# Eight-core hybrid decoder layer: decay rows moved ahead of the weight splits, and the 64-row merge spread over two quarters of the array

**Trace summary.** How to read it: one execution, slowest core, us unless ns; L and a number is a source line. 1 busy time by engine, 2 the same in 40 slices (tenths; PEclk the granted TensorE clock), 3 DMA queues, 4 the chain that set the end, 5 groups by cost and what they waited for, 6 DMA issues and landing times.

```text
span 875.5 us, 19724 instructions; the slowest of 8 cores (869.0 to 875.5 us)
## 1 busy us (share of the span) xinstructions
PE 815.5 (93%) x7180; PEld 688.2 (79%) x7180; DVE 587.7 (67%) x950; ACT 461.0 (53%) x784; POOL 47.3 (5%) x64
## 2 busy tenths in 40 slices
PE   5988999898989899898899999999998999799996
PEld 4877788787878788787678899877786987688884
DVE  4447666665767567576648376678857863878777
ACT  4343535345353535445342555477767564666664
POOL 1011110202020010202000000000000000000000
PEclk9898999999999999999999988899998889888889
DMA  8401201101010100111223375446879994699990
GB/s 262 164 25 30 70 2 32 45 27 49 27 49 27 50 2 27 50 51 49 57 72 100 118 241 185 154 166 209 264 222 291 310 341 143 209 301 318 329 333 24
DMA packets 34125, 118.69 MB, mean 136 GB/s; under 512 B 4208, under 2 KB 5616, under 8 KB 34032
## 3 DMA queue, kind: packets, MB, share of 16 engines
q1 hardware_dynamic: 33024, 113.78, 40.2%
q0 software_dynamic: 1008, 3.67, 1.4%
HBM read 116.91 MB, written 0.52 MB: 134 GB/s over the span
## 4 chain that ended last, share of the span: by engine, by line
PE 74%; DVE 10%; issue 6%; ACT 6%; DMA 2%; DVEq 1%; SPq 0%; ACTq 0%
PE PP L254 6%; PE PP L256 6%; PE PP L255 6%; PE PP L233 6%; PE PP L235 5%; PE PP L234 5%; PE DB L876 4%; DMA raw<-in_weights 2%; PE ai_p L235 2%; PE ai_p L233 2%; PE ai_p L234 2%; DVE wlo L228 2%; PE DC L856 2%; ACT whi L223 2%; PE ai_p L254 2%
## 5 line engine op out<-in xcount | busy, mean ns | idle before, releaser
L228 DVE TENSOR_TENSOR wlo<-raw,whi 128x1024 fp32r<-128x1024 f32 x114 | 137.8, 1227 | 46.6 <-ACT whi L223 44.7
L223 ACT ACTIVATE whi<-raw 128x1024 fp32r<-128x1024 f32 x114 | 117.7, 1054 | 19.7 <-DMA raw<-in_weights 13.2
L233 PE MATMUL PP<-xh,whi 128*128 128x512 f32 (+2 forms) x320 | 124.9, 390 | 0.7 <-ACTq L1286 0.7
L235 PE MATMUL PP<-xh,wlo 128*128 128x512 f32 (+2 forms) x320 | 116.6, 364 | 0.0
L234 PE MATMUL PP<-xl,whi 128*128 128x512 f32 (+2 forms) x320 | 116.2, 363 | 0.0
L254 PE MATMUL PP<-whi,xh 128*128 128x512 f32 x166 | 71.3, 429 | 6.0 <-DVE wlo L228 4.8
L235 PEld LDWEIGHTS PP<-xh,wlo 128*128 128x128 f32 x320 | 61.1, 191 | 9.8
L256 PE MATMUL PP<-whi,xl 128*128 128x512 f32 x166 | 68.4, 412 | 0.0
L255 PE MATMUL PP<-wlo,xh 128*128 128x512 f32 x166 | 68.4, 412 | 0.0
L233 PEld LDWEIGHTS PP<-xh,whi 128*128 128x128 f32 x320 | 61.5, 192 | 7.6 <-issue 1.0
L234 PEld LDWEIGHTS PP<-xl,whi 128*128 128x128 f32 x320 | 61.5, 192 | 6.2
(11 more groups left out here) (408 smaller groups left out, 1835.6 us busy)
## 6 DMA issues: line engine op xcount, KB each, us to landing
raw<-in_weights SPq DMA_DIRECT2D x153, 512.0 KB, 5.5
pr<-in_weights SPq DMA_DIRECT2D x20, 512.0 KB, 7.9
oa<-in_weights SPq DMA_DIRECT2D x10, 512.0 KB, 7.6
qT<-in_weights SPq DMA_DIRECT2D x10, 512.0 KB, 7.7
ga<-in_weights SPq DMA_DIRECT2D x10, 512.0 KB, 7.4
xn<-in_x_frame SPq DMA_DIRECT2D x8, 512.0 KB, 12.2
turned_p<-in_ln_g POOLq DMA_DIRECT2D x3, 512.0 KB, 4.8
turned_p<-in_ln_b POOLq DMA_DIRECT2D x3, 512.0 KB, 6.9
```

What stands on the lines that cost most here:

```text
L223: act.activation(split_part(k, u, 0), tiles(k.raw[raw_slot(u)]), ACT.Copy).then_inc(k.w_rounded, 1)
L228: dve.tensor_tensor(split_part(k, u, 1), tiles(k.raw[raw_slot(u)]), split_part(k, u, 0).bitcast(F32), ALU.subtract).then_inc(k.w_split, 1)
L233: pe.matmul(out, w_hi, x_hi, start=first, stop=False)
L235: return pe.matmul(out, w_lo, x_hi, start=False, stop=last)
```

**Old kernel.**

- time, median of 3 runs (lowest, highest): 878.45 us (877.31, 879.91)
- time of the profiled execution: 876.7 us
- its span, slowest core (all cores 869.0 to 875.5): 875.5 us
- TensorE busy: 815.5 us, 93%
- VectorE busy: 587.7 us, 67%
- ScalarE busy: 461.0 us, 53%
- GpSimd busy: 47.3 us, 5%
- DeltaNet steps in the span: about 62 to 450 us, 48 to 50 us each
- granted TensorE clock in seven of these steps, share of full speed: 0.90 to 1.00

**Computes.**

```python
def unit_lower_inverse(n):
    C = n.shape[-1]
    t = jnp.eye(C, dtype=n.dtype) + n
    p = n
    for _ in range(int(math.log2(C)) - 1):
        p = p @ p
        t = t + t @ p
    return t
...
    dq = l2_normalize(dq.reshape(hd)) * (DN_HEAD_DIM ** -0.5)
    dk = l2_normalize(dk.reshape(hd))
...
    gam = jnp.cumsum(g, axis=-1)
    dec_incl = jnp.exp(jnp.where(incl, gam[..., :, None] - gam[..., None, :], -jnp.inf))
    dec_strict = jnp.where(strict, dec_incl, 0.0)
    kb = k * beta[..., None]
    n = -jnp.einsum('bhncd,bhnsd->bhncs', kb, k) * dec_strict
    t = unit_lower_inverse(n)
    u = jnp.einsum('bhncs,bhnsd->bhncd', t, v * beta[..., None])
    w = jnp.einsum('bhncs,bhnsd->bhncd', t, kb * jnp.exp(gam)[..., None])
    k_dec = k * jnp.exp(gam[..., -1:] - gam)[..., None]
...
    _, o = lax.scan(step, state0, xs)
```

**Change tried.** In a step, VectorE's reduction over the squares and the rows made from it (`dve_rows`) come before the remainder subtractions of the units 3h + 4 and 3h + 5; ScalarE's part (`act_rows`) comes before the rounding of unit 3h + 5. The rounding and the remainder of unit 3h + 4 move to the 64-row merge. GpSimd's scaling of the keys moves from the end of one step into the next, behind its other work. In the merge, chunks 4 to 7 are held in the other half of the partitions: `ta` and `u64` for them lie in the opposite rows, and a new tile `nx` holds the blocks of `nT` that they need there, by two more ScalarE copies; their matmuls are issued alternately with those of chunks 0 to 3.

```diff
@@ -662,6 +662,8 @@
         pn, d32 = sb("dn_pn", [P, TT, SUB]), sb("dn_d32", [P, TT, SUB])
 
         u32, ta, u64 = sb("dn_u32", [P, TT, SUB]), sb("dn_ta", [P, TT, CHUNK]), sb("dn_u64", [P, TT, CHUNK])
+
+        nx = sb("dn_nx", [P, TT // 2, CHUNK])
         st = sb("dn_stats", [P, TT + 1])
         rowA = sb("dn_rowA", [P, TT])
         rowQ = sb("dn_rowQ", [P, 1])
@@ -903,11 +905,13 @@
 
 
             pe.wait_ge(s.ta_done, g + 1)
-            for c in range(TT):
-                last = pe.matmul(HALVES[c // 4][BLOCKS[1], c % 4 * CHUNK:(c % 4 + 1) * CHUNK],
-                                 ch(nT[b], c)[BLOCKS[0], BLOCKS[1]], ta[BLOCKS[0], c, :], start=True, stop=True)
-                if c % 4 == 3:
-                    last.then_inc(s.u64_done, 1)
+            for c in range(4):
+                o = slice(c * CHUNK, (c + 1) * CHUNK)
+                first = pe.matmul(HALVES[0][BLOCKS[1], o], ch(nT[b], c)[BLOCKS[0], BLOCKS[1]], ta[BLOCKS[0], c, :],
+                                  start=True, stop=True)
+                last = pe.matmul(HALVES[1][BLOCKS[0], o], nx[BLOCKS[1], c, :], ta[BLOCKS[1], 4 + c, :], start=True, stop=True)
+            first.then_inc(s.u64_done, 1)
+            last.then_inc(s.u64_done, 1)
             link(19)
             share()
             pe.wait_ge(s.silu_done, 3 * g + 3)
@@ -917,11 +921,13 @@
             last.then_inc(s.v_turned, 1)
             link(20)
             pe.wait_ge(s.u64_copied, 2 * g + 2)
-            for c in range(TT):
-                last = pe.matmul(HALVES[c // 4][BLOCKS[0], c % 4 * CHUNK:(c % 4 + 1) * CHUNK],
-                                 u64[BLOCKS[1], c, :], ch(nT[b], c)[BLOCKS[1], BLOCKS[1]], start=True, stop=True)
-                if c % 4 == 3:
-                    last.then_inc(s.x64_done, 1)
+            for c in range(4):
+                o = slice(c * CHUNK, (c + 1) * CHUNK)
+                first = pe.matmul(HALVES[0][BLOCKS[0], o], u64[BLOCKS[1], c, :], ch(nT[b], c)[BLOCKS[1], BLOCKS[1]],
+                                  start=True, stop=True)
+                last = pe.matmul(HALVES[1][BLOCKS[1], o], u64[BLOCKS[0], 4 + c, :], nx[BLOCKS[0], c, :], start=True, stop=True)
+            first.then_inc(s.x64_done, 1)
+            last.then_inc(s.x64_done, 1)
             pe_keys(pe, h, 0)
             share()
             link(21)
@@ -1053,6 +1059,7 @@
             for e in range(4):
                 last = copy(pd[B32[e], :, 0, :], tiles(nT[b][:, :])[B32[e], :, B32[e]])
             last.then_inc(s.q0_copied, 1)
+            copy(nx[BLOCKS[1], :, :], tiles(nT[b][:, :])[BLOCKS[0], 4:8, BLOCKS[1]])
             copy_proj(act, h, K, 0)
             if h == HEADS:
                 round_unit(k, act, V_UNITS + 2)
@@ -1074,22 +1081,26 @@
             if g == 0:
                 act.wait_ge(s.zeros, 1)
             for e in range(2):
-                copy(ta[B32[e], :, B32[e]], d32[B32[e], :, :])
+                copy(ta[B32[e], 0:4, B32[e]], d32[B32[e], 0:4, :])
+                copy(ta[B32[2 + e], 4:8, B32[e]], d32[B32[e], 4:8, :])
             link(slot(5, 0))
             for e in range(4):
                 copy(tiles(nT[b][:, :])[B32[e], :, B32[e]], pd[B32[e], :, 1, :])
             link(slot(5, 1))
             act.wait_ge(s.x32_done, g + 1)
             corner = tiles(DC[:, 0:2 * P], SUB)
-            copy(ta[B32[1], :, B32[0]], corner[B32[1], :, :]).then_inc(s.ta_done, 1)
+            copy(ta[B32[1], 0:4, B32[0]], corner[B32[1], 0:4, :])
+            copy(ta[B32[3], 4:8, B32[0]], corner[B32[1], 4:8, :]).then_inc(s.ta_done, 1)
             copy(tiles(nT[b][:, :])[B32[0], :, B32[1]], corner[B32[0], :, :]).then_inc(k.chain.t_diagonal, 1)
+            act.wait_ge(k.chain.t_diagonal, 2 * g + 2)
+            copy(nx[BLOCKS[0], :, :], tiles(nT[b][:, :])[BLOCKS[1], 4:8, BLOCKS[1]])
             link(slot(6, 0))
+            if h < HEADS:
+                round_unit(k, act, 3 * h + 4)
             link(slot(6, 1))
             silu(act, h, K)
             act.wait_ge(s.u64_done, 2 * g + 1)
             copy(u64[BLOCKS[1], 0:4, :], tiles(HALVES[0][BLOCKS[1], 0:2 * P], CHUNK)).then_inc(s.u64_copied, 1)
-            if h < HEADS:
-                round_unit(k, act, 3 * h + 4)
             act.wait_ge(s.x64_done, 2 * g + 1)
             copy(tiles(nT[b][:, :])[BLOCKS[0], 0:4, BLOCKS[1]],
                  tiles(HALVES[0][BLOCKS[0], 0:2 * P], CHUNK)).then_inc(k.chain.t_done, 1)
@@ -1101,9 +1112,9 @@
                 act.activation(table[:, :], k.one_col[:, :], ACT.Ln)
             act_squares(act, h, 1)
             act_chain_end(k, act, chain_bank, g - 1)
+            act_rows(act, h)
             if h < HEADS:
                 round_unit(k, act, 3 * h + 5)
-            act_rows(act, h)
             copy_proj(act, h, V, 1)
 
         def dve_keys(dve, h, j):
@@ -1209,8 +1220,10 @@
             link(slot(6, 0))
             conv(dve, h, K, (3,))
             link(slot(6, 1))
+            if h < HEADS:
+                rest_unit(k, dve, 3 * h + 4)
             dve.wait_ge(s.u64_done, 2 * g + 2)
-            dve.tensor_copy(u64[BLOCKS[1], 4:8, :], tiles(HALVES[1][BLOCKS[1], 0:2 * P], CHUNK)).then_inc(s.u64_copied, 1)
+            dve.tensor_copy(u64[BLOCKS[0], 4:8, :], tiles(HALVES[1][BLOCKS[0], 0:2 * P], CHUNK)).then_inc(s.u64_copied, 1)
             link(19)
 
             def values(j):
@@ -1223,20 +1236,17 @@
             link(20)
             dve.wait_ge(s.x64_done, 2 * g + 2)
             dve.tensor_copy(tiles(nT[b][:, :])[BLOCKS[0], 4:8, BLOCKS[1]],
-                            tiles(HALVES[1][BLOCKS[0], 0:2 * P], CHUNK)).then_inc(k.chain.t_done, 1)
+                            tiles(HALVES[1][BLOCKS[1], 0:2 * P], CHUNK)).then_inc(k.chain.t_done, 1)
             dve_keys(dve, h, 0)
             conv(dve, h, Q)
             values(1)
             dve_keys(dve, h, 1)
+            dve_rows(dve, h)
             if h < HEADS:
-                rest_unit(k, dve, 3 * h + 4)
                 rest_unit(k, dve, 3 * h + 5)
-            dve_rows(dve, h)
 
         def pool_keys(pool, h):
 
-            if h == HEADS:
-                return
             pool.wait_ge(s.kn_copied, 2 * h + 2)
             pool.wait_ge(s.kde_done, h + 1)
             pool.tensor_tensor(tiles(kn[h % 2][:, :]), tiles(kn[h % 2][:, :]), bc(kde[:, :], P),
@@ -1252,8 +1262,7 @@
                 o = slice(c * n, (c + 1) * n)
                 last = pool.tensor_tensor(qd[b][:, c, o], qd[b][:, c, o], qT[:, o], ALU.mult)
             last.then_inc(k.chain.qd_done, 1)
-            pool_keys(pool, g + 1)
-
+            pool_keys(pool, g)
         @on(nc.sync)
         def _(sync):
             load_units(k, sync, 5, 3 * HEADS + 1 + RAW_SLOTS)
@@ -1317,7 +1326,6 @@
                 pool.memset(qd[b][:, :, :], 0.0).then_inc(s.qd_zero, 1)
             pool.wait_ge(k.set_up.gam_done, 1)
             pool.memset(ta[:, :, :], 0.0).then_inc(s.zeros, 1)
-            pool_keys(pool, 0)
             for g in range(HEADS):
                 pool_step(pool, g)
 
```

**Estimate beforehand.** The prediction took TensorE to bound the kernel in the DeltaNet stage. It summed 16.7 us (gap) + 6.5 (merge overlap) - 2 (moved rounding) = about 21 us, to 857 us, range 850 to 865.

**Effect.** Change in run time: -3.3%.

The changed kernel takes 849.08 us (median of 10 runs) beside 878.70 us for the kernel before; the ratio is 0.9667, with a 95% interval of 0.964 to 0.9694: about 29 us less. The forecast was 857 us with a range of 850 to 865, so the direction was right and the gain was larger than the range allowed, by about 1 us.

What follows compares the result with a forecast made beforehand.

Steps and rivals of the forecast that it cites:

- a gap that closes: At the end of seven DeltaNet steps, TensorE's 2.38 us wait for the decay rows goes: 7 x 2.38 = 16.7 us.
- matmuls that overlap: In the two merge products, two quarters of the array halve each of 16 products: 8.5 us at most, 6.5 counted.
- a rounding in a new place: One ScalarE rounding (1.05 us) moves behind the rows, ahead of the next step's exponentials; nearly all slack, 2 us off in all.
- the rows were forecast 0.4 us ahead of TensorE: At a step's end, rows ready at about 353.3, before TensorE's last matmuls ahead of them end at 353.71.
- the clock with the wrong sign: On TensorE, a lower granted clock under denser work, named among the less sure points; no size given.
- The added copies of ScalarE: In the merge, ScalarE's extra copies, about 0.4 us each, were said to fall where it is idle.

**Why the forecast had the direction, and missed the size by a term that it left out.**

The forecast was 857 us, 850 to 865. It counted 16.7 us for a gap that closes, 6.5 us for matmuls that overlap, less 2 us for a rounding in a new place: 21 us, where 29 were measured (849.1 us, ratio 0.9667, and 0.9662 on another chip).

**The main cause of the gain: TensorE no longer stops at the end of a step (one head of the DeltaNet stage), and that is worth more than the length of the stop.** Before, it waited 2.38 us in each step for the decay rows (2.16 us in the first of the seven: 16.4 us in all). The sum of squares now begins right behind the squares, the rows are ready at 331.32 in the step shown and TensorE takes them at 331.50. That term was right, 16.7 forecast and 16.4 measured (0.1 us of it is left in the first step): the rows were forecast 0.4 us ahead of TensorE, and they come 0.2 us ahead.

**The step that failed: the gap was priced by its own length alone, and the clock behind it was left out.** In 33 of 48 steps (six steps on eight cores) TensorE's granted clock fell to 0.50, the level of 1.2 GHz, for 3.4 us, at or shortly after the start of the rows (in the step looked at work went on at 356.1 and the clock was down from about 357.0 to 360.4 us); the same matmuls took 4.19 us there and 2.57 in a step whose clock held. These steps took 50.57 us and the others 48.99. 33/48 x 1.58 = 1.09 us a step, 7.6 us over seven; the seventh, the last head's, shows it on 5 of 8 cores. With only the idle time filled by ten useless matmuls and all else as before, every step took 48.9 to 49.1 us and the kernel 853.4 us instead of 861.5, a ratio of 0.9914 (0.9897 to 0.9931): 7.4 us. The Trainium skill, "TensorE: Matmul & The Clock Gate", section "HAM oscillation — how this bites in real kernels", describes the same for a kernel whose TensorE waits for DMA in every tile: it goes on cold after each wait, and pays the transition every time instead of once. The trace here agrees in part: the wait is for VectorE and 2.38 us long, the clock fell behind 33 of 48 of them and not behind each, and the matmuls right behind the stop still ran at full speed in the step shown. The forecast even named the clock with the wrong sign, as something that denser work might lower; in this stage denser work kept it at 1.00.

**The merge** was forecast at 6.5 us. A product takes 0.6 us instead of 1.07 (322.49 to 323.11 in the changed kernel), two products a step; with the rows moved ahead and the merge left in one quarter the steps took 47.02 us, and with both parts 46.11, so 0.91 us a step and 7.3 us over eight. Near the forecast, a little above. The Trainium skill, "TensorE: Matmul & The Clock Gate", section "Part 3: Packing small matmuls — row/col tiling", says that matmuls in different tiles of the array run at the same time. The trace here agrees: in the changed kernel's timeline each pair of the two quarters starts within 0.01 us.

```profile
322.49 0.27 PE L926 MATMUL DB<-K,dn_u 64*64 64x64 f32 x1
322.50 0.27 PE L928 MATMUL DB<-dn_nx,dn_u 64*64 64x64 f32 x1
...
323.11 0.66 PE L817 MATMUL DC<-ident,kT 128*128 128x128 f32 x4
```

**The rounding in its new place** was forecast at 2 us in all. It stands ahead of ScalarE's copy for the recurrent chain, and TensorE waits 0.34 to 0.40 us for that in each step from the second on: 2.6 us over seven. With the merge alone, where the rounding keeps its old place, that wait is not there, so most of the rounding lies in slack but not all, much as forecast. The added copies of ScalarE caused no wait of TensorE that the trace shows.

**The sum again:** 16.4 + 7.6 + 7.3 - 2.6 = 28.7 us, where 29 were measured. By steps: 50.08 us before, 1.09 for the clock, 1.97 for the gap less the new wait, 0.91 for the merge, 46.11 after. The stretch from the first to the last rows holds 27.3 of the 29 us. In the last head's step, from its rows to TensorE's first matmul of the next stage, the eight cores took 44.43 us on average before and 43.00 after, 1.4 us. That is somewhat less than the prices above would give (0.91 for the merge and 1.09 for the clock, less 0.37 for the new wait: 1.6 us). The rest, under 1 us, lies in the later stages, which the change leaves alone.

**What stays open:** why the clock falls in some steps and not in others after the same stop. With stops of 2.16 us (the first) and 2.38 us it fell in 33 of 48 steps of the kernel before, in 24 of 48 where the merge used two quarters one after the other, and in 11 of 48 where it used them in turn, the rows in their old place each time. Each of these is one traced execution. The mean granted clocks of several executions on the other chips stand in the same order: 0.979 for the kernel before (20 executions), 0.982 and 0.985 for the two merges (3 each), 0.989 with ten idle matmuls (6). Whether the length of the step decides it was not tried.

**What to carry to other kernels.**

A stop of TensorE, where TensorE is the bound, costs its own length and, where the granted clock falls behind it, the work that is then done at half speed as well: here 2.38 us and, in two of three cases, 1.6 us more. Compare the lengths of equal steps before a forecast. Two clear groups (here 49.0 and 50.6 us) with the same waits say that there is a second cost, and a look at the granted clock behind the wait shows whether it is this one. If such a stop can't be removed, filling it with idle matmuls that end just before the awaited data comes is worth a trial (here 10 of them gained 7.4 us, while 16, which overran the stop by 1.2 us, gained nothing).

**What the runs showed of the hardware that was not expected.**

- A stop of 2.38 us is enough to halve the clock, and so was one of 2.16 us, on 7 of 8 cores. In the long steps the slow stretch lasts 3.4 us and begins between 0.2 us before and 1.4 us after the start of the rows: in the step shown the eight matmuls of the rows still ran at full speed (1.07 us). With no stop, or with the stop filled, none of the steps shows it.
- Matmuls of two quarters overlap here only where they are neighbours in the order of issue, by and large: a product takes 1.07 us in one quarter, 0.89 in two quarters one after the other, 0.6 in turn.
- The same program differs between chips: the kernel before takes 878.7 us on the first chip and 861.1 and 861.5 us on the two others, the changed kernel 849.1 and 833.1 us. The steps of this stage in the changed kernel have the same length on both (means 46.11 and 46.16 us). The later stages differ: on the first chip the changed kernel has a granted clock of 0.81 for 157 to 215 us on each core, on the other chip on no core at all. From 750 to 830 us, the changed kernel on the first chip and on the other (length, busy time of the five engines, granted clock, DMA share, GB/s):

```profile
750.00:830.00 80.00, 80.00 (x315) 66.37 (x314) 62.15 (x65) 50.69 (x64) 0.00 (x0) 0.81 0.92 303
```

```profile
750.00:830.00 80.00, 73.54 (x324) 58.23 (x322) 69.27 (x77) 53.89 (x69) 0.00 (x0) 0.99 0.81 276
```
